# Third pass of a two-layer trunk: rows transposed by VectorE and a trip through DRAM instead of by TensorE

## The edit

The 32 transposes on TensorE of each of nine blocks, and their two PSUM slots, go. After each tile's `a3`, VectorE transposes its normalized rows in 32x32 blocks into one of two buffers `xt` (`turn`). SyncE stores `xt` in four pieces to a DRAM buffer `h1_d`, waits for them, and loads the tile back with channels on partitions (`h1r`). SyncE does this ahead of the next load of `mix3`. Then `chan` scales and shifts one tile: channel groups 0 to 3 on ScalarE, 4 to 7 on VectorE, in operations of 128x128 from SBUF, where before each handled 128x512 from PSUM. `xt` and `h1r` take the places of `th` and `m1`, so the load waits until the block before is done with `m1`. The value product of tile t waits for `chan` of tile t. In the plan, `d3` of tile 0 moves behind the last `a3`; `chan` of tiles 0 and 1 stands among the `d2` and `d3` of this block, `chan` of tile 2 ahead of the first value product, and `chan` of tile 3 behind `d2` and `d3` of tile 3.

```diff
     def out3(s):
         stage("a3", {"a3": 1}, prs=s["rs"], t=s["t"], **block(s["b"]))
+        if s["b"]:
+            stage("turn", t=s["t"], **block(s["b"]))
+
+    def chan(b, t):
+        stage("chan", t=t, **block(b))
...
-    def trans3(b):
-        for p in range(2):
-            stage("trans3", {"h": 1}, slot=True, p=p, **block(b))
...
         else:
+            chan(b, 2)
             v = [vals(b, 0)]
             if back:
                 fin2(back)
+            chan(b, 3)
             v.append(vals(b, 1))
...
             d1 = fin1(b, 1)
-            fin2(d0)
+            fin2(d0, add=False)
             out3(a23)
+            fin3(d0)
             d2 = fin1(b, 2)
+            chan(nb, 0)
             fin2(d1, add=False)
-            trans3(nb)
             fin2(d2, add=False)
             fin3(d1)
+            chan(nb, 1)
             fin3(d2)
             back = fin1(b, 3)
...
+    h1_d = nc.dram_tensor("h1_d", [N_BLOCKS, 4, 128, D], BF16, kind="Internal").ap()
...
+        keep = where[0]
+        h1r = at("h1r", [128, 4, D], BF16)
+        where[0] = keep - 4096
+        xt = at("xt", [128, 2, D], BF16)
+        where[0] = keep
         m1 = at("m1", [128, 4, 512], F32)
...
# SyncE
+                elif k == "turn":
+                    b, t = a["b"], a["t"]
+                    i = 4 * (b - 1) + t
+                    e.wait_ge(xt_ok, i + 1)
+                    for q in range(4):
+                        e.dma_start(out=h1_d[b, t].rearrange("(p j) (q n) -> q j p n", p=4, q=4)[q],
+                                    in_=xt[32 * q:32 * q + 32, t % 2].rearrange("j (p n) -> j p n", p=4)).then_inc(h1_out, 16)
+                    e.wait_ge(h1_out, 64 * (i + 1))
+                    e.wait_ge(g_ok, 8 * b)
+                    e.dma_start(out=h1r[:, t], in_=h1_d[b, t]).then_inc(h1_in, 16)
+                if k == ("turn" if a.get("b") else "a3") and a["t"] == 3:
...
# TensorE, stage v
+                    if a["b"]:
+                        e.wait_ge(h1_ok, 4 * (a["b"] - 1) + a["t"] + 1)
+                        e.wait_ge(h1d_ok, 4 * (a["b"] - 1) + a["t"] + 1)
...
# ScalarE
-                elif k == "trans3" and a["p"] == 0:
-                    e.wait_ge(full[a["sl"]], a["sn"] + 1)
+                elif k == "chan":
+                    b, t = a["b"], a["t"]
+                    e.wait_ge(h1_in, 16 * (4 * (b - 1) + t + 1))
                     for c in range(4):
-                        ins = e.activation(out=h1T[:, c, :], in_=SLb[a["sl"]][:, c * 512:(c + 1) * 512], func=AF.Identity,
-                                           scale=Gc[1][:, c, a["j"]:a["j"] + 1], bias=Sc[1][:, c, a["j"]:a["j"] + 1])
-                    ins.then_inc(free[a["sl"]])
+                        ins = e.activation(out=h1T[:, c, t * 128:(t + 1) * 128].rearrange("j (q i) -> j q i", q=4),
+                                           in_=h1r[:, t].rearrange("j (q c i) -> j q c i", q=4, i=32)[:, :, c], func=AF.Identity, scale=Gc[1][:, c, a["j"]:a["j"] + 1], bias=Sc[1][:, c, a["j"]:a["j"] + 1])
+                    ins.then_inc(h1_ok)
...
# VectorE
-                elif k == "trans3" and a["p"] == 1:
...
+                elif k == "chan":
+                    b, t = a["b"], a["t"]
+                    e.wait_ge(h1_in, 16 * (4 * (b - 1) + t + 1))
+                    if t == 0:
+                        e.wait_ge(th_ok, 8 * b)
+                    for c in range(4, 8):
+                        ins = e.tensor_scalar(out=h1T[:, c, t * 128:(t + 1) * 128].rearrange("j (q i) -> j q i", q=4),
+                                              in0=h1r[:, t].rearrange("j (q c i) -> j q c i", q=4, i=32)[:, :, c],
+                                              scalar1=Gc[1][:, c, a["j"]:a["j"] + 1], scalar2=Sc[1][:, c, a["j"]:a["j"] + 1],
+                                              op0=ALU.mult, op1=ALU.add)
+                    ins.then_inc(h1d_ok)
+                elif k == "turn":
+                    b, t = a["b"], a["t"]
+                    i = 4 * (b - 1) + t
+                    e.wait_ge(x1n_ok, 4 * b + t + 1)
+                    if t == 0:
+                        e.wait_ge(m1_ok, 8 * b)
+                    if i >= 2:
+                        e.wait_ge(h1_out, 64 * (i - 1))
+                    e.transpose(out=xt[:, t % 2], in_=x1n[:, t, :].rearrange("k (m p i) -> k p m i", p=4, i=32)).then_inc(xt_ok)
```

More of the change, by code:

```diff
@@ L247, in vals @@
     def vals(b, t, t_sl=None):
-        stage("v", {"rs": 1, "v": 1}, slot=True, t=t, t_sl=t_sl or spots("trans3", 2), **block(b))
+        stage("v", {"rs": 1, "v": 1}, slot=True, t=t, t_sl=t_sl or (), **block(b))
         return plan[-1]
@@ L615, in build_program @@
         y_out = [sem("y_out%d" % i) for i in range(2)]
+        h1d_ok = sem("h1d_ok")
+        xt_ok, h1_out, h1_in, h1_ok = sem("xt_ok"), sem("h1_out"), sem("h1_in"), sem("h1_ok")
         x1_ok, x1n_ok, vg_ok, bn_ok, vn_ok, th_ok, m1_ok, g_ok, y_ok = (
@@ L776, in sync_program @@
                         e.dma_start(out=x3[1][:, t, :], in_=rows(1, t, 1, "x")[:, 0, :]).then_inc(x3_in[1], 16)
-                elif k == "a3" and a["t"] == 3:
+                elif k == "turn":
[9 more added lines that the diff above has]
+                if k == ("turn" if a.get("b") else "a3") and a["t"] == 3:
                     b = a["b"]
@@ L784, in sync_program @@
                         e.dma_start(out=gateP0[:], in_=gp_d[0, 1:2].partition_broadcast(128)).then_inc(gp_in[0], 16)
-                elif k == "d3":
+                if k == "d3":
                     b, t = a["b"], a["t"]
@@ L1049, in tensor_program @@
                                lambda kk: W_out[:, kk, i * 512:(i + 1) * 512], done if i else None)
[L1050 to L1056, removed]
                 elif k == "v":
```

## The program it belongs to

```python
def mixer_c(h, p):
    w_in, ln_g, ln_b, w_s, b_s, w_out = p
    u, v, gate = jnp.split(h @ w_in, 3, axis=-1)
    u = jax.nn.gelu(u)
    v = layernorm(jax.nn.gelu(v), ln_g, ln_b)
    vb = v.reshape(B, T // CHUNK, CHUNK, SGU_GROUPS, SGU_GROUP_DIM)
    sv = jnp.einsum('gpq,bnqgc->bnpgc', w_s, vb) + b_s.T[:, :, None]
    return (u * sv.reshape(B, T, C_WIDTH) * jax.nn.silu(gate)) @ w_out
...
        h = rmsnorm(x, norm_pre[l]) * (1 + scale) + shift
...
        x = x + gate * rmsnorm(out, norm_post[l])
```

## The kernel as it stood

| | us |
|---|---|
| time, median of 3 runs (lowest to highest) | 1842.31 (1839.97 to 1842.69) |
| profiled execution: its own time | 1841.74 |
| profiled execution: span of the slowest core | 1840.7 |
| spans of the eight cores | 1833.1 to 1840.7 |
| TensorE matmul busy | 1780.1 (97%) |
| ScalarE busy | 1005.9 (55%) |
| VectorE busy | 925.9 (50%) |
| GpSimd busy | 261.9 (14%) |

### One profiled run, no edit

One profiled execution on the slowest core, in us unless ns is written; L12 is line 12 of the kernel. 1 busy time (PEld: TensorE's weight loads), 2 busy tenths in 40 slices (PEclk: granted clock), 3 DMA queues, 4 the chain that ended last, 5 costly groups with the idle time before them and its releaser, 6 DMA issues.

```text
span 1840.7 us, 34752 instructions; the slowest of 8 cores (1833.1 to 1840.7 us)
## 1 busy us (share of the span) xinstructions
PE 1780.1 (97%) x12659; PEld 924.5 (50%) x12659; DVE 925.9 (50%) x1494; ACT 1005.9 (55%) x1411; POOL 261.9 (14%) x439
## 2 busy tenths in 40 slices
PE   5899999999999999999999998999999999999997
PEld 1444545445555555555555554444444444444443
DVE  2455656523333333311111125777867777777776
ACT  1255554457777777777777765434424434344342
POOL 1111111100000200000000001313314213133140
PEclk9899999999999999999999999999999999999999
DMA  9959898332313982121010002113123031130211
GB/s 245 222 165 251 247 248 255 118 110 89 110 47 104 182 203 88 58 77 53 2 53 1 13 12 104 58 58 115 35 81 115 1 115 69 47 126 22 82 47 46
DMA packets 58811, 187.43 MB, mean 102 GB/s; under 512 B 8979, under 2 KB 17299, under 8 KB 53013
## 3 DMA queue, kind: packets, MB, share of 16 engines
q1 hardware_dynamic: 50454, 167.04, 28.1%
q0 software_dynamic: 6752, 18.04, 5.9%
q10 hardware_dynamic: 1440, 0.12, 0.1%
HBM read 153.62 MB, written 47.49 MB: 109 GB/s over the span
## 4 chain that ended last, share of the span: by engine, by line
PE 80%; DVE 6%; DMA 5%; issue 3%; POOL 3%; ACT 2%; SPq 0%; another core or an unknown queue 0%; DVEq 0%; POOLq 0%; ACTq 0%
PE ps L806 37%; PE ps L991 14%; PE ps L1005 14%; PE ps L988 8%; PE ps L894 2%; DMA rs_d<-sb_rstd 2%; DMA sb_ada_f<-w_ada0b 2%; POOL sb_rstd L1565 2%; ACT sb_junk L1105 2%; PE ps L967 1%; PE ps L1054 1%; PE ps L1075 1%; POOL sb_epsd L1563 1%; DVE sb_z L1551 1%; DVE sb_z L1479 1%
## 5 line engine op out<-in xcount | busy, mean ns | idle before, releaser
L1182 ACT ACTIVATE sb_PT<-ps 128x1024 bf16<-128x1024 f32 x552 | 536.2, 1021 | 155.9 <-PE ps L988 155.9
L991 PE MATMUL ps<-sb_q,sb_ckvT 128*128 128x512 bf16 x1088 | 326.5, 382 | 0.0
L1005 PEld LDWEIGHTS ps<-sb_ckv_aug,sb_PT 128*128 128x128 bf16 x4416 | 275.4, 98 | 73.7 <-issue 11.1
L1005 PE MATMUL ps<-sb_ckv_aug,sb_PT 128*128 128x129 bf16 x4416 | 304.0, 220 | 2.6 <-DVE sb_Oc L1406 0.9
L806 PE MATMUL ps<-sb_h1T,sb_W_inc 128*128 128x512 bf16 x1280 | 282.8, 379 | 0.0
L1563 POOL TENSOR_SCALAR sb_epsd<-sb_ms 128x1 f32<-128x1 f32 (+1 forms) x150 | 67.1, 447 | 1089.4 <-ACT sb_junk L1105 1086.6
L1406 DVE COPY sb_Oc<-ps 128x387 f32<-128x387 f32 (+1 forms) x60 | 27.2, 510 | 369.3 <-PE ps L1005 368.7
L806 PEld LDWEIGHTS ps<-sb_h1T,sb_W_inc 128*128 128x128 bf16 x1280 | 124.0, 98 | 143.9
L1105 ACT ACTIVATE sb_junk<-ps 128x1024 bf16<-128x1024 f32 (+2 forms) x160 | 106.9, 675 | 138.4 <-PE ps L806 98.2
L988 PE MATMUL ps<-sb_q,sb_kpeT 64*128 64x512 bf16 x1088 | 165.1, 381 | 0.0
L1214 ACT ACTIVATE sb_uu<-ps 128x512 f32<-128x512 f32 x80 | 47.8, 597 | 193.6 <-PE ps L806 191.3
(11 more groups left out here) (177 smaller groups left out, 1971.2 us busy)
## 6 DMA issues: line engine op xcount, KB each, us to landing
sb_ada_s<-w_ada SPq DMA_DIRECT2D x32, 512.0 KB, 5.5
sb_x<-xs SPq DMA_DIRECT2D x6, 2048.0 KB, 22.7
sb_xT<-xsT SPq DMA_DIRECT2D x6, 2048.0 KB, 15.0
sa_d<-sb_sa SPq DMA_DIRECT2D x8, 1024.0 KB, 23.1
sb_sa<-sa_d SPq DMA_DIRECT2D x8, 1024.0 KB, 8.7
sb_x3a<-xs SPq DMA_DIRECT2D x16, 512.0 KB, 6.5
sb_x3b<-xs SPq DMA_DIRECT2D x16, 512.0 KB, 6.0
ys<-sb_x3a SPq DMA_DIRECT2D x16, 512.0 KB, 2.8
```

The source lines that it names most:

```text
L991: ins = e.matmul(out, ckvT[:, j * 128:(j + 1) * 128], q_[:, h0 + h, p0:p0 + w], start=not rope_first, stop=rope_first)
L1005: ins = e.matmul(O_acc(n0 + n_), P_[:, c:c + 128], ckv_aug[:, j, 0:129], start=new and (n0 + n_) % 3 == 0, stop=(a["end"] or not a["sample ...
L1182: e.activation(out=PT[:, a["f"] % 4], in_=SL[a["sl"]][:], func=AF.Exp, scale=SM_SCALE).then_inc(free[a["sl"]])
```

## Expected

TensorE was taken to bound the third pass: 2.3 us a block saved, 1.3 us given back to VectorE's lateness, leaving 1.0 us a block, 9 us in all. Forecast 1833 us, range 1820 to 1847 us.

## On the chip

The edit cost 1.1% of the run time.

The kernel takes 1866.86 us (median of five; before 1842.69 us in the same comparison). Two of its five executions fell in a slower state of the chip, with a lower granted clock on one half of the cores (2048.35 and 2128.48 us), so the ratio is that of the three others (1860.88 to 1866.86 us) to before: 1.0114, 95% interval 1.0093 to 1.0135. It is slower by about 1.1%, where 0.5% faster was forecast.

The account below looks back on a forecast made before the run.

Parts of the forecast that it names:

- TensorE loses its turns, 2.3 us a seam: Between third and fourth output product: 0.54 us wait plus turns leave TensorE, 2.3 us a block, about 21 us over nine.
- Some 6 us of VectorE work are added to 8.2 us of room: VectorE around the seam: four turns 4.6 us, scale and shift from 1.90 to 3.4 us; 8.2 of 35 us free.
- Tiles 0 and 1 each come 0.5 to 0.8 us late, 1.3 us together: Their scale stands behind the last turn and additions on VectorE, giving back 1.3 of 2.3 us a block.
- The strongest way to the other side: a turn of twice the price: VectorE's turn costs 2.3 us, VectorE comes 4.6 us later in nine blocks, kernel near 1855 us; slower had chance 0.17.
- The trip through DRAM has time enough for all tiles but the last: Store and reload of turned rows: only the last tile lacks time, and only the fourth value product wants it.
- Narrow operations on ScalarE fit: ScalarE's narrow scale and shift, 500 ns each, 2 us a tile, must fit between two squares.
- Nothing outside the third pass moves: Unstated assumption: the forecast counted only nine blocks of the third pass, 9 us gained in all.

## Looking back

### Why the prediction was wrong

The main cause: at each of the nine seams between two blocks VectorE's queue is full, and its scale and shift of the first two tiles stands so far back in it that TensorE waits for it, 1.92 and 1.47 us at a usual seam and 29.3 us in all, where it had waited 2.3 us in all for its turns before. From the first output product to the first u and gate product a usual seam took 31.57 us in place of 30.02 us, and the nine together took 13.4 us more: that is the loss of the third pass on every core (719 to 720 us on most, 706 us before). It is three fifths of the 22.3 us between the two profiled spans; 1.6 us more lie in the first block of the slowest core (granted clock 0.91 between 1100 and 1140 us, 1.00 before), and 7.2 us lie ahead of the attention. That it is VectorE's queue was shown by experiment: with the same operations and transfers, and only their order changed so that the scale and shift stands ahead of the additions and of the last turn, these waits fell from 29.3 to 1.0 us and the third pass to 702 to 703 us on most cores. That it is not the trip through DRAM was shown by loading, in place of the turned rows, others that had been in DRAM for long: the waits stayed at 29.2 to 30.7 us.

Point by point:

- *TensorE loses its turns, 2.3 us a seam.* Right in size, with some luck. The row it was read from is one of the two dearest seams of nine (a wait of 0.54 us); at the others the wait was 0.17 to 0.24 us, which gives 2.0 us. But the stretch from the first output product to the first u and gate product took 30.0 us at a usual seam, and the eight tiles of products in it take 27.6 us when nothing stands between them (twice 13.81 us), so 2.4 us were there to be won. With the scale and shift moved forward the seams did come down to 27.9 us at the best.
- *Some 6 us of VectorE work are added to 8.2 us of room.* This is the step that failed, and with it the 1.3 us that it allowed for lateness; it failed by place, not by price. The prices were near: a turn 1.25 us (1.1 to 1.2 had been estimated), the narrow scale and shift 3.9 us a block (four groups of 0.97 to 0.98 us; 3.4 us estimated). But the 8.2 us were the free time of a whole stretch of 35 us, and most of it lies where it can't serve. VectorE's long pauses in that stretch, before:

```profile
1382.87 1.28 DVE L1479 SCALAR_TENSOR_TENSOR sb_z<-ps,sb_rstd,sb_gateP 128x1024 f32<-128x1024 f32 x1 [0.91 <-POOL sb_rstd L1565]
1386.39 1.28 DVE L1479 SCALAR_TENSOR_TENSOR sb_m<-ps,sb_rstd,sb_gateP 128x1024 f32<-128x1024 f32 x1 [0.91 <-POOL sb_rstd L1565]
1390.56 1.28 DVE L1479 SCALAR_TENSOR_TENSOR sb_z<-ps,sb_rstd,sb_gateP 128x1024 f32<-128x1024 f32 x1 [0.90 <-POOL sb_rstd L1565]
1397.79 1.28 DVE L1551 SCALAR_TENSOR_TENSOR sb_z<-ps,sb_rstd,sb_gateP 128x1024 f32<-128x1024 f32 x1 [0.53 <-POOL sb_rstd L1565]
1403.27 1.90 DVE L1492 TENSOR_SCALAR sb_h1T<-ps,sb_Gc,sb_mod 128x512 bf16<-128x512 bf16 x4 [0.78 <-PE ps L1054]
1411.61 1.29 DVE L1499 BATCH_NORM_STATS2 sb_bnst<-sb_vg 128x6 f32<-128x512 f32 x2 [2.79 <-ACT sb_vg L1205]
```

  The first two pauses come before any row is normalized, so no turn can use them, and the largest (2.79 us) comes after the value product has started. Between the first normalized rows and the scale only 0.90, 0.53 and 0.78 us are free, 2.2 us, and into that went four turns (5.0 us).
- *Tiles 0 and 1 each come 0.5 to 0.8 us late, 1.3 us together.* The mechanism was right, the size was 3.4 us of waits. Counted from the first output product of the seam shown, the scale of tile 0 was done after 15.75 us, where the whole scale had been done after 15.02 us: 0.7 us later only, although four turns had gone in, since they filled the 2.2 us of pauses, one `d2` (the operation that closes an output product, 1.28 us) now stands behind the scale, and one tile takes half the time of four. But TensorE, without its turns, was through with the output products after 13.98 us, where before it had started the value product after 16.57 us, and so it waited 1.92 us. The scale of tile 1 was done 5.1 us after that of tile 0, behind two `d2` and an addition (3.8 us) and a pause of 0.38 us; a value product takes 3.6 us, so TensorE waited again, 1.47 us. The added work and the earlier deadline made the first wait, the place in the queue the second. A gain of 1.0 us a seam became a loss of 1.55 us at a usual seam (30.02 us before, 31.57 us after, from the first output product to the first u and gate product).
- *The strongest way to the other side: a turn of twice the price.* The kernel came out slower, but not by this: the turn cost 1.25 us and not 2.3 us.
- *The trip through DRAM has time enough for all tiles but the last.* Right, and the last one had time as well in the change. It became a limit only with the scale and shift moved forward, where the last scale waited up to 1.55 us for its load and held up a PSUM slot.
- *Narrow operations on ScalarE fit.* Right: 480 ns each, and no wait of TensorE at these seams is put down to ScalarE.
- *Nothing outside the third pass moves.* The sum took this for granted. In the profiled executions the attention begins 7.2 us later on the slowest core, after instructions that the change leaves as they were: one core of each neighbouring pair is late in the first pass, 403 to 406 us against 391 to 396 us. A DRAM buffer of the same size added to the kernel before made it take 1.0022 times as long (1.0008 to 1.0036); yet with the trip sent through an old buffer the change still took 1.0095 times the time of before (1.0064 to 1.0125), its attention still began at up to 405.7 us, and the spans of its pairs still stood 9.6 us apart (6.6 us before). The cause of this part of the loss stays open.

Two places of the Trainium skill bear on the prices. "VectorE: DVE Perf Modes", in the section on the three transpose paths, gives 390 ns on TensorE and 311 ns on VectorE for 128x128 in bf16; here 32 turns in a row took TensorE 1.95 us, 61 ns each, and VectorE 1.245 us for eight such squares, 156 ns each, so by the measured numbers the turn went to the dearer engine, though the page has it the other way. The same page says, in the section on the errata, that an instruction that reads SBUF pays a fixed extra latency, so that many small ones cost more. That small ones cost more for their columns is in the rows: a quarter of the columns took ScalarE 480 in place of 776 ns and VectorE 308 in place of 535 ns, before from PSUM and after from SBUF. That reading SBUF is the reason they do not show: of the same size, 128x128, ScalarE took 497 ns from PSUM and 480 ns from SBUF in the run after.

### What to carry to other kernels

Room on an engine counts only between the moment its new work can begin and the moment its result is wanted; sum the pauses of that stretch from the timeline, not the free share of a wider one. When work leaves the bounding engine, the deadline of everyone who feeds it moves forward by as much, so the added work and the earlier deadline count together. And where a queue is full, put the operation that the bounding engine waits for first ahead of those that are wanted later: here the order alone took away 28 of 29 us of waits. It is no cure for a full queue, though: 18 us of other waits came in their place, 12.8 us of them at the next stage, whose input had been moved back.

### What was not expected of the hardware

One core of each neighbouring pair runs the first pass later than the other, and which one it is changes from one execution to the next. In the profiled executions the attention starts of the two lay 4.2 us apart in the mean before, 11.9 us in the change and 15.9 us in the change with the scale and shift moved forward, although the first pass has the same instructions in all of them. The spans of the two cores, which hold the third pass too, differed by 7.2 us in the mean of 19 executions of the kernel before, 10.7 us in three of the change and 16.3 us in eight with the scale and shift moved forward. "HBM Reference" of the Trainium skill says that the two cores of a pair share the bandwidth of one memory; no run here shows whether that has a part in it, and the runs don't explain why the gap differs by kernel.
